# Seven block products for six pairs of projection units in a three-mixer float32 kernel

### What does this kernel compute?

```python
def second_block(x, norm_in_g, w_in, pool_w, pool_scale, ...):
    u = rms_norm_2(x, norm_in_g)
    proj = u @ w_in                        # 1024 x 1024 by 1024 x 4096
    pool_x, pool_z, m_x, m_z = split(proj) # 1024 columns each
    y_pool = pool_mixer(pool_x, pool_w, pool_scale) * silu(pool_z)
    y_m = mlstm_branch(m_x, ...) * silu(m_z)
    return rms_norm_2(x + concat([y_pool, y_m]) @ w_out, norm_out_g)
```

### What does the change do?

The pairs of units that start at 14, 18, 22 (pool gates) and 24, 26, 28 (mLSTM gates) of the 32 run as seven block products. A pair is a 2 x 2 block product over (k halves) x (token halves): each of the products P1 to P7 has 4 k-tiles x 3 matmuls of 512 columns. Four of them take sums of weight blocks, made by VectorE (pair_sum) and split by GpSimd and VectorE; four take differences of operand blocks, made once: the stored input x2 is loaded again, scaled by the gain on ScalarE, subtracted on VectorE and split. These blocks lie over u_rows and c_rows, which are therefore stored to DRAM row by row, and loaded back from the end of the last pair on. Partial results are copied out of PSUM by ScalarE and added by VectorE; the row work of the gates is put around it in another order, and four of its row copies move to ScalarE. The diff, cut to its core:

```diff
+PAIRED = (14, 18, 22, 24, 26, 28)
+SECOND = [BASE[4] + offset for offset in PAIRED]
+ORDER2 = ("P1", "P5", "P6", "P2", "P7", "P3", "P4")
+LOW_ORDER2 = ("P5", "P6", "P7", "P3")
+T_SLOT = {"P5": 0, "P7": 1, "P6": 2, "P4": 3}
+T_LOWS = ("P5", "P6", "P7", "P4")
...
+def lead(job):
+
+    return sum(1 for s in SECOND if s // 2 < job // 2) % 2
...
+        t_raw = nc.alloc_sbuf_tensor_at("t_raw", [P, 4, QUAD, HALF], F32, offset=phase_start)
+        t_lo = nc.alloc_sbuf_tensor_at("t_lo", [P, 4, QUAD, HALF], F32R, offset=phase_start)
+        t_hi = nc.alloc_sbuf_tensor_at("t_hi", [P, 4, QUAD, HALF], F32R, offset=at[0] - 4 * KT * S)
...
+        def slot_of(name):
+
+            half = ORDER2.index(name) % 4 // 2
+            col0 = ORDER2.index(name) % 2 * HALF
+            return half, slice(col0, col0 + HALF)
+
+        def accumulator2(p, name):
+
+            b = bank(SECOND[p])
+            if name == "P2":
+                return pair[1 - b][:, 0:HALF]
+            if name in ("P5", "P3"):
+                return pair[1 - b][:, HALF:S]
+            return pair[b][:, 0:HALF]
...
-            return (job + (job >= BASE[5])) % 2
+            return (job + (job >= BASE[5]) + lead(job)) % 2
...
+            T_PARTS = ((0, 0), (0, 1), (1, 1), (1, 0))
+
+            def load_block(slot):
+
+                rows, half = T_PARTS[slot]
+                sp.dma_start(t_raw[:, slot, :, :],
+                             x2_dram[QUAD * rows:QUAD * (rows + 1), :, half * HALF:(half + 1) * HALF]
+                             .rearrange("k p c -> p k c")).then_inc(t_loaded[rows], 16)
+
+            for t in range(KT):
+                weights_to(BASE[4] + t + 7)
+                sp.wait_ge(u_ready, t + 1)
+                sp.dma_start(u_dram[t], u_rows[:, t, 2:2 + S]).then_inc(rows_stored, 16)
+                sp.wait_ge(c_ready, t + 1)
+                sp.dma_start(c_dram[t], c_rows[:, t, :]).then_inc(rows_stored, 16)
+                if t == 0:
+                    sp.wait_ge(x_stored, 32 * KT)
+                if t in (3, 5, 7):
+                    sp.wait_ge(rows_stored, ROWS_STORED0 + 32 * (t + 1))
+                    for slot in ((0, 1) if t == 3 else (2,) if t == 5 else (3,)):
+                        load_block(slot)
...
+            def load_head(h):
+
+                sp.dma_start(c_rows[:, 2 * h:2 * h + 2, :],
+                             c_dram[2 * h:2 * h + 2].rearrange("k p s -> p k s")).then_inc(row_in[h], 16)
+                sp.dma_start(u_rows[:, 2 * h:2 * h + 2, 2:2 + S],
+                             u_dram[2 * h:2 * h + 2].rearrange("k p s -> p k s")).then_inc(row_in[h], 16)
+
             for t in range(KT):
                 weights_to(min(BASE[4] + 29 + t, BASE[5] + 4))
+                if t == KT - 4:
+                    sp.wait_ge(unit_done, plain(BASE[4] + 30))
+                    sp.wait_ge(rows_stored, ROWS_STORED0 + 32 * KT)
+                    load_head(0)
                 sp.wait_ge(mz_ready, t + 1)
                 sp.dma_start(mz_dram[t], y_d[:, t % 2, :]).then_inc(mz_stored[t % 2], 16)
+                if t == KT - 3:
+                    for h in range(1, MH):
+                        load_head(h)
...
+            def block2(p, name):
+
+                s, i = SECOND[p], ORDER2.index(name)
+                half, cols = slot_of(name)
+                hi, lo = w_hi[:, half, cols], w_lo[:, half, cols]
+                if name in LOW_ORDER2:
+                    pool.wait_ge(sum_made, 4 * PAIRS + 4 * p + SUM_OF[name] + 1)
+                    src = w_sum[:, SUM_OF[name] % 3, :]
+                elif name == "P4":
+                    pool.wait_ge(w_loaded[(s + 1) % RAW], 16 * ((s + 1) // RAW + 1))
+                    src = w_raw[:, (s + 1) % RAW, HALF:S]
+                else:
+                    pool.wait_ge(w_loaded[s % RAW], 16 * (s // RAW + 1))
+                    src = w_raw[:, s % RAW, 0:HALF] if name == "P1" else w_raw[:, s % RAW, HALF:S]
+                if i < 4:
+                    pool.wait_ge(unit_done, plain(s - 1 + i // 2))
+                else:
+                    pool.wait_ge(product_done, 7 * PAIRS + 5 * p + i - 3)
+                pool.tensor_copy(hi, src).then_inc(w_hi_done, 1)
+                if name not in LOW_ORDER2:
+                    pool.wait_ge(w_hi_done, cast_at(p, name))
+                    pool.tensor_tensor(lo, src, hi, ALU.subtract).then_inc(block_made if name == "P1" else w_split, 1)
+
             for u in range(BASE[1], BASE[5]):
-                split(u)
+                if u in SECOND:
+                    for name in ORDER2:
+                        block2(SECOND.index(u), name)
+                elif not in_pair(u):
+                    split(u)
...
+            def product2(p, name):
+
+                s = SECOND[p]
+                b = bank(s)
+                half, cols = slot_of(name)
+                if name in T_SLOT:
+                    hi, lo = t_hi[:, T_SLOT[name]], t_lo[:, T_SLOT[name]]
+                else:
+                    hi, lo = operands[name]
+                first = name in ("P1", "P2", "P5")
+                if name in LOW_ORDER2:
+                    pe.wait_ge(sum_low, low_at(p, name))
+                elif name == "P1":
+                    pe.wait_ge(block_made, 3 * PAIRS + p + 1)
+                else:
+                    pe.wait_ge(w_split, plain(s + 1 if name == "P2" else s + 2))
+                if name == "P1":
+                    pe.wait_ge(pair_free[b], s // 2)
+                elif name in ("P5", "P2"):
+                    pe.wait_ge(pair_free[1 - b], s // 2)
+                elif name == "P6":
+                    pe.wait_ge(copied, copied_at(p, "P1"))
+                elif name == "P7":
+                    pe.wait_ge(copied, copied_at(p, "P6"))
+                elif name == "P3":
+                    pe.wait_ge(copied, copied_at(p, "P5"))
+                else:
+                    pe.wait_ge(c22_added, PAIRS + p + 1)
+                if p == 0 and name in T_SLOT:
+                    pe.wait_ge(t_low, T_LOW0 + T_LOWS.index(name) + 1)
+                for k in range(QUAD):
+                    at = slice(cols.start + k * P, cols.start + (k + 1) * P)
+                    for n, (w, x) in enumerate(((w_hi, hi), (w_hi, lo), (w_lo, hi))):
+                        mm = pe.matmul(accumulator2(p, name), w[:, half, at], x[:, k, :],
+                                       start=(first and k == 0 and n == 0),
+                                       stop=(k == QUAD - 1 and n == 2), skip_group_check=(not first))
+                mm.then_inc(unit_done if name in ("P3", "P4") else product_done, 1)
+
+            def unit_pair(p, after_p6=None, after_p7=None):
+
+                for name in ORDER2:
+                    product2(p, name)
+                    if name == "P6" and after_p6 is not None:
+                        after_p6()
+                    if name == "P7" and after_p7 is not None:
+                        after_p7()
...
+            def key_weights():
+
+                pe.wait_ge(bd_made, 1)
+                for i in range(KT):
+                    mm = pe.matmul(aux[:, S + i * P:S + (i + 1) * P], bd[:, 1, i, :], bd[:, 0, i, :],
+                                   start=True, stop=True)
+                mm.then_inc(m_done, 1)
+
             for t in range(KT):
-                unit(BASE[4] + 24 + t, BASE[4] + 24 + t, op_hi, op_lo, "in")
-                if t == KT - 3:
+                u = BASE[4] + 24 + t
+                if u in SECOND:
+                    unit_pair(SECOND.index(u))
+                if not in_pair(u):
+                    unit(u, u, op_hi, op_lo, "in", between=key_weights if t == KT - 1 else None)
...
+            def block_scaled(rows, k):
+
+                act.wait_ge(t_loaded[rows], T_LOADED0 + 32)
+                part = t_raw[:, 2 * rows:2 * rows + 2, k, :]
+                col_k = gain_both[:, QUAD * rows + k:QUAD * rows + k + 1]
+                link(act.activation(part, part, ACT.Copy, scale=col_k), t_scaled)
+
+            def block_hi(name, made):
+
+                act.wait_ge(t_summed, T_SUMMED0 + made)
+                act.wait_ge(rows_stored, ROWS_STORED0 + 32 * KT)
+                act.wait_ge(part_lo, part_made(KT - 1, 1))
+                link(act.activation(t_hi[:, T_SLOT[name]], t_raw[:, T_SLOT[name]], ACT.Copy), t_hi_made)
...
+            def row_copies():
+
+                act.wait_ge(row_dve, 1)
+                link(act.activation(reset_row[d0, :], f_row[d0, :], ACT.Copy))
+                link(act.activation(reset_row[d1, :], reversed_row(f_row[d1, :]), ACT.Copy))
+                link(act.activation(a_row[d0, :], i_row[d0, :], ACT.Copy))
+                link(act.activation(a_row[d1, :], reversed_row(i_row[d1, :]), ACT.Copy))
+                signal(bm_made)
...
+            def mixer_silu(t, src):
+
                 act.wait_ge(mz_scaled, t + 1)
-                link(act.activation(y_d[:, t % 2, :], y_d[:, t % 2, :], ACT.Silu), mz_ready)
-                if t == 0:
```

(251 more changed lines are left out.)

56 lines of the change are left out of this document (40 added, 16 removed).

### What does the profiler show before the change?

How to read it: one execution, slowest core, us unless ns; L and a number is a source line. 1 busy time by engine, 2 the same in 40 slices (tenths; PEclk the granted TensorE clock), 3 DMA queues, 4 the chain that set the end, 5 groups by cost and what they waited for, 6 DMA issues and landing times.

```text
span 1728.1 us, 21486 instructions
## 1 busy us (share of the span) xinstructions
PE 1688.1 (98%) x8240; PEld 1396.5 (81%) x8240; DVE 1155.3 (67%) x1406; ACT 686.1 (40%) x879; POOL 492.0 (28%) x345
## 2 busy tenths in 40 slices
PE   8999999999999999999999999999999999999997
PEld 6888888887788888887888877788888788778885
DVE  8987887436678777777685898335564367788223
ACT  7211113235655665556611422011025667682003
POOL 4354554333101111010032323223233222214331
PEclk9999999999999999999999999999999999999999
DMA  6012125141010011100522211211123311336102
GB/s 228 25 73 74 49 98 207 49 171 37 25 37 18 20 37 38 37 23 15 207 93 97 84 39 37 79 68 43 69 80 127 122 50 62 122 134 249 45 23 98
DMA packets 41829, 137.92 MB, mean 80 GB/s; under 512 B 5644, under 2 KB 6028, under 8 KB 41472
## 3 DMA queue, kind: packets, MB, share of 16 engines
q1 hardware_dynamic: 41440, 136.02, 21.9%
q10 hardware_dynamic: 288, 0.52, 0.1%
HBM read 104.81 MB, written 31.59 MB: 79 GB/s over the span
## 4 chain that ended last, share of the span: by engine, by line
PE 85%; DVE 10%; ACT 3%; issue 2%; DMA 0%; POOL 0%; SPq 0%; DVEq 0%; POOLq 0%; ACTq 0%
PE pair L991 38%; PE pair L1178 9%; PE pair L1252 9%; PE pair L1315 5%; PE aux L1288 4%; PE pair L1301 3%; PE pair L1002 1%; PE pair L1596 1%; PE aux L1467 1%; PE pair L1066 1%; PE aux L991 1%; PE pair L1010 1%; DVE stat_b L2583 1%; PE pair L1581 1%; PE pair L1609 1%
## 5 line engine op out<-in xcount | busy, mean ns | idle before, releaser
L852 POOL CAST w_hi<-w_raw 128x1024 fp32r<-128x1024 f32 x88 | 101.2, 1150 | 945.1 <-issue 941.0
L854 POOL TENSOR_TENSOR w_lo<-w_raw,w_hi 128x1024 fp32r<-128x1024 f32 x88 | 224.0, 2546 | 7.1
L991 PE MATMUL pair<-op_hi,w_hi 128*128 128x512 f32 x702 | 217.3, 391 | 1.9 <-DVE op_lo L2220 1.0
L991 PE MATMUL pair<-op_lo,w_hi 128*128 128x512 f32 x702 | 216.3, 389 | 0.0
L991 PE MATMUL pair<-op_hi,w_lo 128*128 128x512 f32 x702 | 216.2, 389 | 0.0
L991 PEld LDWEIGHTS pair<-op_hi,w_hi 128*128 128x128 f32 x702 | 131.4, 188 | 32.6 <-issue 2.9
L991 PEld LDWEIGHTS pair<-op_hi,w_lo 128*128 128x128 f32 x702 | 131.8, 188 | 27.6
L991 PEld LDWEIGHTS pair<-op_lo,w_hi 128*128 128x128 f32 x702 | 131.8, 188 | 27.6
L1909 ACT ACTIVATE pt_hi<-pair 128x1024 fp32r<-128x1024 f32 x60 | 61.7, 1028 | 127.9 <-issue 84.3
L2215 DVE TENSOR_TENSOR pt_lo<-pair,pt_hi 128x1024 fp32r<-128x1024 f32 x60 | 73.5, 1224 | 53.6 <-ACT pt_hi L1909 50.0
L1252 PE MATMUL pair<-opb_hi,w_hi 128*128 128x512 f32 x256 | 101.7, 397 | 1.1 <-DVEq L136 0.6
(11 more groups left out here) (472 smaller groups left out, 3735.1 us busy)
## 6 DMA issues: line engine op xcount, KB each, us to landing
w_raw<-weight_units SPq DMA_DIRECT2D x106, 512.0 KB, 4.1
xa<-x_t SPq DMA_DIRECT2D x15, 512.0 KB, 7.6
xf<-y_dram SPq DMA_DIRECT2D x12, 512.0 KB, 4.5
x_dram<-xa SPq DMA_DIRECT2D x8, 512.0 KB, 6.2
xc<-x_dram SPq DMA_DIRECT2D x8, 512.0 KB, 7.9
x_dram<-xc SPq DMA_DIRECT2D x8, 512.0 KB, 2.8
y_dram<-y_d SPq DMA_DIRECT2D x8, 512.0 KB, 2.7
mz_dram<-y_d SPq DMA_DIRECT2D x8, 512.0 KB, 2.9
```

Source lines behind the costliest of these rows:

```text
L852: pool.tensor_copy(w_hi[:, u % 2, :], w_raw[:, u % RAW, :]).then_inc(w_hi_done, 1)
L854: pool.tensor_tensor(w_lo[:, u % 2, :], w_raw[:, u % RAW, :], w_hi[:, u % 2, :], ALU.subtract).then_inc(w_split, 1)
L991: mm = pe.matmul(acc[:, cols], w, x[:, kx, cols], start=(first and k == 0 and n == 0), stop=(last and k == KT - 1 and n == 2))
```

### How long did it take before?

| quantity | value |
|---|---|
| time, median of 3 runs | 1730.28 us (1729.15 to 1730.6) |
| profiled execution, span | 1728.1 us |
| TensorE matmuls busy | 1688.1 us (98%) |
| VectorE, ScalarE, GpSimd busy | 67%, 40%, 28% |
| chain that ended last, by engine | TensorE 85%, VectorE 10%, ScalarE 3% |
| granted TensorE clock, mean | 0.997 |
| DMA, mean of the span; busiest of 40 slices | 80 GB/s; 249 GB/s |

### What happened to the run time?

The kernel now needs 1.6% more time.

The change made the kernel slower: 1758.05 us (1756.33 to 1759.55) against 1730.01 us, ratio 1.0161 [1.0146, 1.0175]. The forecast was 1722.5 us.

A forecast was written before the change was run, and what follows sets the result against it. The prediction took TensorE to bound the changed stretch: 16.3 us saved, less 3, 2.5, 1 and 2 us, gives 7.8 us, so 1722.5 us, range 1715 to 1732; faster 0.70, same 0.13, slower 0.17.

The forecast's parts named there:

- six pairs save 72 matmuls, 16.3 us, all on the path: TensorE's projection chain: 84 matmuls a pair instead of 96, 0.227 us each, saving 2.72 us a pair, 16.3 us in all.
- GpSimd's split of the plain unit behind a pair costs about 1 us at each of three places: Plain unit behind a pair: 3.69 us of cast and subtract, only 2.72 us of P4 to hide them; 3 us lost.
- only about 1 us of the operand blocks' eight VectorE passes shows: First pair: eight VectorE passes of 2048 columns, about 2.45 us each, of which about 1 us shows.
- ScalarE's row copies ahead of the copy of P1 cost 2.5 us: Last pair: four copies, about 1.06 us each, behind VectorE's late signal, delay the copy P6 waits for; about 2.5 us.
- the way to the other side: Strongest way to slower: reload delays gate stores and head's rows 12 us more, VectorE stalls pairs 1 us each; near 1735 us.
- the reload costs 2 us, with some 7 us spare: Behind the projection: 6 MB queued ahead of the last gate's store take 25 us over two units; 7 us spare, 2 us lost.
- Its own 12 us and six times 1 us: The slower case's sizes: 12 us more delay of gate stores and head's rows by the reload, 1 us stall each pair.

### Why was the prediction wrong?

The main cause of the 28 us: the seven-product pairs made TensorE wait for VectorE and GpSimd inside the projection (23.1 us), and it ran at half clock behind several of the waits (at most 15.2 us by the granted clock; the same matmuls kept TensorE busy for 12.1 us less once the waits were reordered away). That took the saving of 16.3 us and 22.9 us more. The rows' way through DRAM cost 3.4 us behind the projection, and was ready to cost more. It was shown by moving work in the engines' orders, with the same work and bytes: with the orders of VectorE and GpSimd and of ScalarE's row copies changed the kernel took 1740.29 us instead of 1758.05, and with the order of the transfers changed as well 1731.51 us, beside 1729.34 us for the kernel before. Even then the pairs brought no gain: in the profiled execution 6.9 us of the 16.3 still went into short waits in the block products, 4 us into longer busy time of TensorE, and 4.7 us into the stretch behind the last unit.

- The step that six pairs save 72 matmuls, 16.3 us, all on the path: the pace was right: 24 matmuls of a block product took 5.48 us, 0.228 us each. But the path did not stay on TensorE.
- The step that GpSimd's split of the plain unit behind a pair costs about 1 us at each of three places: the mechanism was right, the size was not. The waits were 1.8 us each: cast and subtraction took 1.04 + 3.22 us, where the rows before gave 1.10 + 2.59. With the split made in two halves these waits went, and 5.6 us with them.
- The step that only about 1 us of the operand blocks' eight VectorE passes shows: it failed most. The passes took about 2.3 us each, 18.6 us together, close to the estimate of 2.45 each, but nothing in the prediction says why only 1 us of them should show. They stood in VectorE's order ahead of the scaling of the unit before the first pair. P5, the second product of a pair, needs that unit's bank 2.7 us after the unit's end, where a plain unit left 10.9 us. TensorE waited 5.4 us and then ran at half clock. With two of the eight passes put later, 9.4 us were gone.
- The step that ScalarE's row copies ahead of the copy of P1 cost 2.5 us: they were late, but hidden behind a longer wait. VectorE had the gate rows' operations in its order ahead of the row that frees the bank, and TensorE waited 3.1 and 4.0 us for it at two pairs. In the last pair the copy of P1 ended at 1317.55 us, but P5, which had started after a wait of 4.0 us and ran at half clock, lasted as long, and P6, the third product, started at 1317.69 us. With the gate rows' operations and the copies put behind that row 4.6 us were gone. In the prediction VectorE's longer order was only the way to the other side, at 1 us a pair.
- The step that the reload costs 2 us, with some 7 us spare: the place was right, but the spare time was not there. The wait for the last gate's store ended 8.9 us behind the scaling of the last unit instead of 5.2, and the chain of waits runs through it to the first state product, which came 3.4 us later. The reload also stood ahead of a store that held VectorE, which makes the operands of the key weights behind it (8.97 us from issue to landing); TensorE waited 3.4 us there. Reordering the transfers alone changed nothing (1758.4 us), because VectorE's order held the same key weights. With the other waits removed, the first state product came 15.5 us later behind the last unit than in the kernel before, and reordering the transfers then gave 7.7 us. So it is a second limit behind the first.
- No term stood for the clock: the kernel before ran without gaps at a mean granted clock of 0.997, and that was carried over to a kernel with gaps, whose mean was 0.987 to 0.988.
- The parts do not add. Each change of order moved a part of its gain (4.6, 5.6 and 9.4 us) into the wait at the key weights, which grew from 3.4 to 7.9, 10.1 and 6.8 us.

The prediction's way to the slower side, late stores and VectorE's order, named two of the causes, but put them near 1735 us. Its own 12 us and six times 1 us, added to 1722.5 us, give 1740.5 us.

### What carries over to other kernels?

When a change makes a full engine's work shorter, list for each step when it needs its bank, weights and operands, and walk the helper engines' orders up to that moment; their mean busy share does not tell whether they are there in time (VectorE was busy 29.7 of 34 us ahead of the first pair with TensorE waiting 5.4 us, and as busy without a wait after reordering). Count a wait on TensorE with the half clock that may follow it. What many megabytes put ahead of small transfers cost can stay hidden as long as something else is later: here a better order of the transfers gave nothing at first and 7.7 us once the other waits were gone.

### What did the hardware show that was not expected?

Half clock followed even a wait of 1.8 us. These are rows of the changed kernel's timeline (start us, us, two matmuls each):

```profile
1210.71 0.73 PE L1121 MATMUL pair<-op_hi,w_hi 128*128 128x512 f32 x2 [1.77 <-POOL w_lo L957]
...
1212.76 1.05 PE L1121 MATMUL pair<-op_hi,w_hi 128*128 128x512 f32 x2
1213.61 1.05 PE L1121 MATMUL pair<-op_lo,w_hi 128*128 128x512 f32 x2
...
1216.54 0.62 PE L1121 MATMUL pair<-op_hi,w_hi 128*128 128x512 f32 x2
1216.99 0.62 PE L1121 MATMUL pair<-op_lo,w_hi 128*128 128x512 f32 x2
```

The starts of the second and third row are 0.85 us apart for two matmuls, those of the last two 0.45 us: 1.2 and 2.4 GHz. Yet an equal wait that ended at 1161.89 us was followed by a granted clock of 1.00, and in the profiled execution with two of the operand blocks' low parts put later, where the first pair's wait is gone, none of the three waits of 1.8 us was followed by a slow stretch (granted clock 1.00 from 1130 to 1160, from 1180 to 1215 and from 1320 to 1345 us). Executions of that one kernel differed by 6 us, the slowest at the lowest mean clock (1747.39 us at 0.992, 1753.44 us at 0.988). The Trainium skill, "TensorE: Matmul & The Clock Gate", "What's actually happening", says that the throttled clock is the default and that activity releases it. The trace agrees as far as the two levels and the idle time ahead of the fall go; which waits are followed by it could not be read off here.

VectorE and GpSimd were slow beside each other. GpSimd's subtraction of 128 x 1024 took 3.22 us at 1158.62 us, beside VectorE's product of two tiles in SBUF, and 2.41 us at 1163.37 us, beside VectorE instructions with one operand in PSUM. VectorE's block diagonals of 128 x 128 took 0.30 us each, but 1.02 to 1.23 us from 1352.44 us on, beside GpSimd's select on the decay rows and its next cast; in the run with all changes of order, where GpSimd was idle meanwhile, all 24 took 7.79 us. The Trainium skill, "SBUF — State Buffer", "SBUF: two separate sides", says that the two engines share a pair of ports, and that whichever starts first holds it for its whole instruction, when a VectorE instruction with two inputs in SBUF meets a GpSimd instruction that reads SBUF. The trace agrees with that in direction; no run was made to take it apart.
